# Layer-norm statistics on sums spread over all partitions, the shifts by one fp32r product, folded identities, and three pieces of work put elsewhere in their queues

## The edit

The sum and square sum of a norm become one 512-column fp32 product by the ones matrix each, so that every partition has all tokens' sums in PSUM at once. The diagonals, the spreads and the 128x4 block go. All statistics are now 128x512: ACT squares the mean (`squared_mean`), DVE does `-m*m+eps`, variance, reciprocal and one Newton step on 512 columns, with `minus_mean` of chunks 0 and 1 between. `minus_mean` takes the sum from PSUM times -1/D. The shift product takes `sum_high`, a copy of `ln_sum` rounded to fp32r: DVE makes it in norms 0 and 2, ACT in norm 1. Two sums of products by the halves of the identity become one product by a folded half (`fold`, `fold_gates`, made by DVE in the columns of `par` that held the position embeddings). `split(w+2)` moves ahead of the wait for the residual, and each later split of the loop behind the addition of its round. The split of tile W_OUT[1] goes from POOL to DVE. Bank 6 of pack 0 is copied ahead of the rounding of chunk 1.

```diff
-SIDE_ON_ACT = {0: ((0, 5),), 1: ((0, 6), (0, 7)), 2: ((1, 1),), 5: ((1, 4), (1, 5)), 6: ((1, 6),), 8: ((1, 7),)}
+SIDE_ON_ACT = {0: ((0, 5),), 1: ((0, 7),), 2: ((1, 1),), 5: ((1, 4), (1, 5)), 6: ((1, 6),), 8: ((1, 7),)}
@@ POOL
-            for k in range(44, 49):
+            for k in range(44, 48):
                 split(k)
@@ PE
             for n in range(2):
-                mm(TB[n][:, 0:HALF], hidden[n], ident[:, 0:HALF], True, False)
-                last = mm(TB[n][:, 0:HALF], hidden[n], ident[:, HALF:P], False, True)
+                last = mm(TB[n][:, 0:HALF], hidden[n], fold)
...
-                        mm(TB[2][:, at], tokens, par[0:GATE_ROWS, C_ID:C_ID + 24], True, False)
-                        last = mm(TB[2][:, at], tokens, par[0:GATE_ROWS, C_ID + GATE_LOW:C_ID + GATE_ROWS], False, True)
+                        last = mm(TB[2][:, at], tokens, fold_gates)
...
             def shift(sem, n):
                 pe.wait_ge(sem, n)
-                mm(X[0][:, :], ones[:, :], ln_sum).then_inc(S("shift_done"), 1)
+                mm(X[0][:, :], ones_r[:, :], sum_high[:, :]).then_inc(S("shift_done"), 1)
             def token_mean(n):
-                to_tokens(X[0], ln_sum).then_inc(S("mean_sum"), 1)
+                mm(X[0][:, :], ones[:, :], ln_sum).then_inc(S("mean_sum"), 1)
             def token_var(n, sqs):
-                to_tokens(TB[2], sqs).then_inc(S("var_sum"), 1)
+                mm(TB[2][:, :], ones[:, :], sqs).then_inc(S("var_sum"), 1)
...
-                shift(*after("half_summed", 2 * layer, KC // 2))
+                shift(*after("half_summed", 2 * layer, KC // 2 + 2))
...
-                ple_pack(layer, 0, range(2, 3))
-                spread_mean(n, diag_d)
-                ple_pack(layer, 0, range(3, 4))
-                spread_dev(n)
-                ple_pack(layer, 0, range(4, 8))
+                ple_pack(layer, 0, range(2, 8))
...
-            shift(S("first_summed"), C_FIRST + 1)
+            shift(S("first_summed"), C_FIRST + 2)
...
-            gemm(Idx(W_CONV + 42), Idx(G_CONV + 42), between={3: lambda: spread_mean(1, c_diag_d), 7: lambda: spread_dev(1)})
+            gemm(Idx(W_CONV + 42), Idx(G_CONV + 42))
@@ ACT
+            def squared_mean(n):
+                act.wait_ge(*after("mean_sum", n, 1))
+                f(part, X[0][:, :], ACT.Square, scale=1.0 / D).then_inc(S("ln_step"), 1)
             def deviation(n):
-                f(dev, var, ACT.Sqrt).then_inc(S("ln_root"), 1)
+                f(X[2][:, :], var, ACT.Sqrt).then_inc(S("ln_root"), 1)
...
                 square(n_ln, KC - 1, ln_sq[1], KC - 2)
+                squared_mean(n_ln)
                 ple_out(layer, 0, 0)
...
+                    if j == 1:
+                        ple_out(layer, 0, 6)
...
             with act.Fori(0, 2) as i:
                 conv_slots(i, False)
+            act.wait_ge(S("first_summed"), C_FIRST + 1)
+            f(sum_high[:, :], ln_sum, ACT.Copy).then_inc(S("first_summed"), 1)
             act.wait_ge(*after("shift_done", 1, 1))
@@ DVE
+            def minus_mean(j):
+                stt(chunk(Y, j), X[0][:, :], -1.0 / D, chunk(Y, j), op0=ALU.mult, op1=ALU.add).then_inc(S("less_mean"), 1)
...
+            def statistics(n):
+                dev, step = X[2][:, :], S("ln_step")
+                dve.wait_ge(*after("centred", n, KC))
                 dve.wait_ge(*after("ln_step", n, 1))
+                ts(part, part, -1.0, EPS, ALU.mult, ALU.add).then_inc(step, 1)
+                minus_mean(0)
                 dve.wait_ge(*after("ln_step", n, 2))
                 dve.wait_ge(*after("var_sum", n, 1))
+                stt(var, TB[2][:, :], 1.0 / D, part, op0=ALU.mult, op1=ALU.add).then_inc(S("var"), 1)
+                minus_mean(1)
                 dve.wait_ge(*after("ln_root", n, 1))
                 dve.reciprocal(dev, dev).then_inc(S("ln_guess"), 1)
+                tt(part, var, dev, ALU.mult).then_inc(step, 1)
+                stt(part, part, -0.5, dev, op0=ALU.mult, op1=ALU.mult).then_inc(step, 1)
+                stt(dev, part, 1.5, dev, op0=ALU.add, op1=ALU.mult).then_inc(S("dev_ready"), 1)
...
+                split(Idx(w + 2))
                 for n in range(2):
                     dve.wait_ge(S(f"res_landed{n}"), 16 * (layer + 1))
                 with dve.Fori(0, KC // 4) as i:
                     for k in range(2):
-                        split(Idx(w + 2 + k, 2, i))
                         out_chunk(Idx(w + k, 2, i), Idx(g + k, 2, i), i * 2 + k)
...
                         tt(ln_sum, ln_sum, chunk(Y, i * 2 + k), ALU.add).then_inc(S("half_summed"), 1)
+                        split(Idx(w + 3 + k, 2, i))
+                dve.wait_ge(*after("half_summed", n_ln, KC // 2))
+                dve.tensor_copy(sum_high[:, :], ln_sum).then_inc(S("half_summed"), 2)
...
-                split(Idx(w + 10))
                 out_chunk(Idx(w + 8), Idx(g + 8), 8)
...
+            dve.wait_ge(S("w_split"), W_OUT[1])
+            split(Idx(W_OUT[1]))
             gate_c(KC - 2)
```

More of the change, by code:

```diff
@@ L183, in build @@
         Z = sb("Z", [P, (KC - 2) * T + BLOCKS * NEAR_COLS])
+        tmp_at = nc.sbuf_base
         tmp = sb("tmp", [P, 2688])
@@ L266, in build @@
         ln_sq = [tmp[:, 0:T], tmp[:, T:2 * T]]
-        ln_shift = diag_d = tmp[:, 2 * T:3 * T]
+        ln_shift = tmp[:, 2 * T:3 * T]
         ln_sqs = tmp[:, 3 * T:4 * T]
+        part, var = ln_sq
         UW = T + CONV_K - 1
-        ln_sum = diag_r = tmp[:, 2 * UW + 2 * T:2 * UW + 3 * T]
+        ln_sum = tmp[:, 2 * UW + 2 * T + 4:2 * UW + 3 * T + 4]
+        sum_high = rounded("sum_high", tmp_at, 2 * UW + 2 * T + 4, T)
         U = [tmp[:, n * UW:(n + 1) * UW] for n in range(2)]
         conv_sg = tmp[:, 2 * UW:2 * UW + T]
-        c_shift = c_diag_d = tmp[:, 2 * UW + T:2 * UW + 2 * T]
+        c_shift = tmp[:, 2 * UW + T:2 * UW + 2 * T]
         c_sq = [Z[:, 12 * T:13 * T], Z[:, 13 * T:14 * T]]
@@ L1114, in load_root_table @@
             def load_root_table():
-                f(stat[:, 3 * NT:4 * NT], ones[:, 0:NT], ACT.Sqrt)
+                f(bias[:, 0:NT], ones[:, 0:NT], ACT.Sqrt)
+            def squared_mean(n):
+                act.wait_ge(*after("mean_sum", n, 1))
+                f(part, X[0][:, :], ACT.Square, scale=1.0 / D).then_inc(S("ln_step"), 1)
             def deviation(n):
-                var, dev = stat[:, 2 * NT:3 * NT], stat[:, 3 * NT:4 * NT]
                 act.wait_ge(*after("var", n, 1))
-                f(dev, var, ACT.Sqrt).then_inc(S("ln_root"), 1)
+                f(X[2][:, :], var, ACT.Sqrt).then_inc(S("ln_root"), 1)
             def second_part(layer):
@@ L1256, in _ @@
             square(1, KC - 1, c_sq[1], None)
+            squared_mean(1)
             deviation(1)
@@ L1393, in _ @@
                     dve.tensor_copy(vc4[:, :, :].rearrange("p g d -> p (g d)"), TB[2][:, 0:GROUPS * P]).then_inc(S("cmp_ready"), 1)
+                if i == 9:
+                    dve.wait_ge(S("hidden_summed"), 1)
+                    tt(fold_gates, ident[0:GATE_ROWS, 0:GATE_ROWS - GATE_LOW], ident[0:GATE_ROWS, GATE_LOW:GATE_ROWS],
+                       ALU.add).then_inc(S("masks_ready"), 1)
                 if 10 <= i:
@@ L1666, in add_last, with over_deviation @@
                 tt(sqs, sqs, sq, ALU.add).then_inc(S("sq_summed"), 1)
[L1668 to L1678, removed]
+            def minus_mean(j):
+                stt(chunk(Y, j), X[0][:, :], -1.0 / D, chunk(Y, j), op0=ALU.mult, op1=ALU.add).then_inc(S("less_mean"), 1)
+            def over_deviation(n, j):
+                dve.wait_ge(*after("less_mean", n, j + 1))
+                tt(chunk(Y, j), chunk(Y, j), X[2][:, :], ALU.mult).then_inc(S("normed"), 1)
+            def statistics(n):
+                dev, step = X[2][:, :], S("ln_step")
+                dve.wait_ge(*after("centred", n, KC))
                 dve.wait_ge(*after("ln_step", n, 1))
-                stt(off, mean, -1.0, mean, op0=ALU.mult, op1=ALU.mult).then_inc(step, 1)
+                ts(part, part, -1.0, EPS, ALU.mult, ALU.add).then_inc(step, 1)
+                minus_mean(0)
                 dve.wait_ge(*after("ln_step", n, 2))
-                ts(off, off, EPS, None, ALU.add).then_inc(step, 1)
-                dve.wait_ge(*after("ln_step", n, 3))
                 dve.wait_ge(*after("var_sum", n, 1))
-                stt(var, TB[2][:, 0:NT], 1.0 / D, off, op0=ALU.mult, op1=ALU.add).then_inc(S("var"), 1)
-                dve.wait_ge(*after("centred", n, KC))
-                spread(diag_of_mean, mean).then_inc(S("diag_d"), 1)
+                stt(var, TB[2][:, :], 1.0 / D, part, op0=ALU.mult, op1=ALU.add).then_inc(S("var"), 1)
+                minus_mean(1)
                 dve.wait_ge(*after("ln_root", n, 1))
@@ L1690, in statistics @@
                 dve.wait_ge(*after("ln_guess", n, 1))
-                stt(rr, dev, -0.5, dev, op0=ALU.mult, op1=ALU.mult).then_inc(step, 1)
+                tt(part, var, dev, ALU.mult).then_inc(step, 1)
```

(20 more changed lines are left out.)

17 lines of the change are left out of this document (8 added, 9 removed).

## The program it belongs to

```python
def _layernorm(x, g, b):
    xf = x.astype(jnp.float32)
    mu = jnp.mean(xf, axis=-1, keepdims=True)
    var = jnp.mean(jnp.square(xf - mu), axis=-1, keepdims=True)
    return ((xf - mu) * lax.rsqrt(var + LN_EPS) * g + b)
...
for i in range(DEPTH):
...
    x = _layernorm(DEEPNORM_ALPHA * x + y, post_ln_g[i], post_ln_b[i])
    x = x + (p[i] @ ple_w[i]) * jax.nn.sigmoid(x @ ple_gate_w[i])
```

## Where the time went without the edit

| | |
|---|---|
| median of 3 runs | 2109.95 us (2109.76 to 2110.11) |
| the profiled execution | 2109.43 us, its span 2107.8 us |
| PE busy | 2100.7 us (100% of the span), 10540 matmul records |
| DVE, ACT, POOL busy | 59%, 39%, 17% |
| chain that ended last | PE 96% |
| DMA | 213.63 MB, mean 101 GB/s |

### One profiled run, no edit

How to read it: one execution, slowest core, us unless ns; L and a number is a source line. 1 busy time by engine, 2 the same in 40 slices (tenths; PEclk the granted TensorE clock), 3 DMA queues, 4 the chain that set the end, 5 groups by cost and what they waited for, 6 DMA issues and landing times.

```text
span 2107.8 us, 28778 instructions
## 1 busy us (share of the span) xinstructions
PE 2100.7 (100%) x10540; PEld 1743.7 (83%) x10540; DVE 1253.4 (59%) x2105; ACT 817.5 (39%) x1041; POOL 365.1 (17%) x194
## 2 busy tenths in 40 slices
PE   9999999999999999999999999999999999999999
PEld 7888888888888888888788888888888888887888
DVE  5224575665755746356733588888888873467332
ACT  4224464564654657123722322222223441227221
POOL 0000000000000004000400034444757430004000
PEclk9999999999999999999999999999999999999999
DMA  8222222122122123322233322222222243222331
GB/s 317 81 100 80 81 81 80 63 77 80 63 97 80 60 80 127 129 93 100 88 122 124 135 97 86 97 100 100 100 97 86 97 169 110 87 93 80 137 113 69
DMA packets 33028, 213.63 MB, mean 101 GB/s; under 512 B 3904, under 2 KB 4176, under 8 KB 9408
## 3 DMA queue, kind: packets, MB, share of 16 engines
q1 hardware_dynamic: 28224, 189.54, 25.6%
q0 software_dynamic: 4448, 22.72, 2.7%
q10 hardware_dynamic: 288, 0.52, 0.1%
HBM read 204.39 MB, written 8.39 MB: 101 GB/s over the span
## 4 chain that ended last, share of the span: by engine, by line
PE 96%; DVE 1%; POOL 1%; ACT 1%; issue 0%; DMA 0%; DVEq 0%; ACTq 0%
PE G L488 89%; PE X L488 5%; PE T L488 1%; POOL a_lo L418 1%; PE T L670 1%; DMA Y<-xT_in 0%; DVE a_lo L1293 0%; DVE Y L1884 0%; ACT Z L1091 0%; PE T L791 0%; ACT Y L1163 0%; ACT a_hi L899 0%; DVE w_lo L1288 0%; PE T L796 0%; ACT w_hi L895 0%
## 5 line engine op out<-in xcount | busy, mean ns | idle before, releaser
L488 PE MATMUL G<-a_hi,w_hi 128*128 128x512 f32 (+1 forms) x2780 | 1087.3, 391 | 1.6 <-DVE w_lo L1288 0.6
L488 PE MATMUL G<-a_lo,w_hi 128*128 128x512 f32 (+1 forms) x2780 | 1078.3, 389 | 0.0
L488 PE MATMUL G<-a_hi,w_lo 128*128 128x512 f32 x2764 | 1074.3, 389 | 0.0
L895 ACT ACTIVATE w_hi<-w_raw 128x2048 fp32r<-128x2048 f32 x174 | 333.4, 1916 | 966.5 <-PE G L488 953.6
L1288 DVE TENSOR_TENSOR w_lo<-w_raw,w_hi 128x2048 fp32r<-128x2048 f32 x127 | 294.8, 2321 | 642.1 <-ACT w_hi L895 637.4
L488 PEld LDWEIGHTS G<-a_hi,w_hi 128*128 128x128 f32 x2780 | 522.4, 188 | 112.3 <-DVE w_lo L1288 2.2
L488 PEld LDWEIGHTS G<-a_lo,w_hi 128*128 128x128 f32 x2780 | 522.5, 188 | 107.2 <-issue 1.2
L488 PEld LDWEIGHTS G<-a_hi,w_lo 128*128 128x128 f32 x2764 | 519.3, 188 | 106.8 <-issue 0.2
L1859 DVE SCALAR_TENSOR_TENSOR T<-tmp,par,T 128x512 f32<-128x512 f32 x464 | 306.9, 751 | 0.0
L432 POOL TENSOR_TENSOR w_lo<-w_raw,w_hi 128x2048 fp32r<-128x2048 f32 x46 | 212.3, 4616 | 240.5 <-ACT w_hi L895 240.5
L400 POOL TENSOR_TENSOR a_lo<-Y,a_hi 128x512 fp32r<-128x512 f32 x32 | 44.2, 1403 | 368.1 <-ACT a_hi L899 367.8
(11 more groups left out here) (262 smaller groups left out, 1639.4 us busy)
## 6 DMA issues: line engine op xcount, KB each, us to landing
w_raw<-wall_in SPq DMA_DIRECT2D x174, 1024.0 KB, 4.8
Y<-w_in POOLq DMA_DIRECT2D x2, 2048.0 KB, 16.0
Y<-xT_in POOLq DMA_DIRECT2D x4, 1024.0 KB, 8.1
x_residual<-Y POOLq DMA_DIRECT2D x16, 256.0 KB, 3.7
Y<-x_residual POOLq DMA_DIRECT2D x4, 1024.0 KB, 5.6
out<-Y POOLq DMA_DIRECT2D x15, 256.0 KB, 3.7
w_raw<-wall_in SPq DMA_DIRECT2D x12, 256.0 KB, 7.7
Z<-xT_in SPq DMA_DIRECT2D x6, 512.0 KB, 9.3
```

What stands on the lines that cost most here:

```text
L488: return pe.matmul(o, l, r, start=start, stop=stop)
L895: f(w_hi[:, w.slot, :], w_raw[:, w.slot, :], ACT.Copy).then_inc(S("w_hi"), 1)
```

## Timing with the edit

The edit cost 1.0% of the run time.

The changed kernel takes 2130.59 us (median of four runs, 2130.13 to 2137.67), the one before 2110.03 beside it: a ratio of 1.0102, 95% interval 1.0083 to 1.0122, 1% slower. The forecast was 2126.5, so its direction and range held, but 4.1 us are missing from its sum. Some executions of most of these kernels, the one before among them, take about 7 us longer (the 2137.67 is one), and no run here shows why, so medians are compared. The profiled execution took 2130.87 us, 21.4 more than the one before.

A forecast was written before the change was run, and what follows sets the result against it. PE's list of products plus its waits was taken to bound the kernel; terms -1.4 -1.9 +9.8 +4.4 -1.7 +8.4 -1.1 gave +16.5 on 2109.43, 2125.9, with 0.5 for the median 2126.5 us; range 2115.5 to 2136.

The forecast's parts named there:

- Folds and the moved splits: Folded identities halve fp32 products on the chain, -1.4 us; earlier split(w+2) and W_OUT[1] split on DVE remove waits, -1.1.
- norm 1's statistics: Norm 1: two spreads go, sums become two 512-column fp32 products; PE waits for none of it, -1.7 us.
- the two short waits: PE's waits of 0.6 us on a split (`w_lo`) and 0.5 on an `out_chunk`, forecast to go with the moved splits.
- The shift waits: PE stands before the shift for `sum_high`: DVE's copy in norms 0 and 2, +9.8 us; ACT's in norm 1, +4.4.
- Rival 3: The shift does not wait because copies are done before PE arrives; the 14.2 us go; chance 0.08.
- The shift product: In all three norms the shift product falls from 0.86 to 0.23 us, -1.9 in all.
- The tails: Norms 0 and 2, statistics to first gate product: wide reciprocal, bank 7 stand and POOL's lock delay it, +8.4 us.
- Rival 1: The 512-column reciprocal is one pass of 0.7 us, so the tails give -1.7 for +8.4, 2116.4 us; chance 0.10.
- the walk: Step-by-step timing of norm 0's statistics: first `over_deviation` at 1011.7, PE stands 4 us ahead of bank 7.
- Rival 2, the clock: PE's clock falls at five new stands, up to 2.6 us each; two or three give 2132 to 2135; chance 0.16.
- the rows of the start: First 24 records after idling took 216 ns each, later ones 109; such a fall costs up to 2.6 us.

The follow-up runs named there:

- first experiment: The changed kernel with DVE's copy `sum_high` of norms 0 and 2 moved ahead of the split of tile w+10; 2117.5 us.
- all three shifts relieved: The changed kernel with DVE's `sum_high` copy ahead of the split of tile w+10 (norms 0, 2) and norm 1's copy made by POOL; 2111.82 us.
- second experiment: The changed kernel with norm 1's shift again an fp32 product of `ln_sum`, without ACT's copy; 2125.63 us.
- PE was kept busy: The changed kernel with unread products in PE's list, 20 ahead of each shift and 12 ahead of bank 7 of pack 0; 2124.71 us.

## Looking back

### Why the prediction was right, and by what it was short

*Folds and the moved splits* (-1.4, -1.1): the first shift is reached 2.0 us earlier, and from norm 1's shift to norm 2's it is 2.7 less, where norm 1's statistics (-1.7) and the second of the two short waits lie. Together -4.7 for the forecast -4.2, and the two rows are gone. Right, as far as the traces go; no run undid these parts one by one.

*The shift waits* (+9.8, +4.4): 9.4 and 4.4, on the copies named. Right. The cause is shown: the copy moved ahead of the split (first experiment), or made by POOL instead of behind ACT's rounding and `silu_z` (all three shifts relieved), leaves PE no wait. The second experiment does not tell the copy's place from the copy itself, as it has none. Rival 3 (no wait) is out.

*The shift product* (-1.9): it gave 0.5. In norm 0 it takes 0.50 on the chain, as it also does with 1.00 granted where PE was kept busy and then waited a moment; in norms 1 and 2 it takes 0.80, on the lower clock. Where PE does not wait first it is 0.23, as forecast.

*The tails* (+8.4): +7.5. The reciprocal was priced at 4.1 us by the slope of two narrow rows and takes 3.37, 6.6 ns a column, so the first `over_deviation` came earlier than the walk had it, and the stand at bank 7 was 2.9 us, not 4. The split of pack 1 was locked for 1.0 us (1.3 forecast). Rival 1 is out. The Trainium skill (VectorE: DVE Perf Modes, the fixed hardware budget) has the reciprocal's divide repeated eight times, an estimate of 4.3 us; the row of 3.37 is below that and decides. One link of this step was wrong though its number held: unless the clock is low in pack 1, it is not PE's own work on pack 1 that sets the gate pair but DVE's list, as the 27.31 and 27.32 show. At full clock the reciprocal is worth 2.7 us of this (27.33 to 24.65) and POOL's lock 1.0 (27.33 to 26.29); if the two add, which no run tested, they are the whole tail.

*Rival 2, the clock* (0.16): this is the step that failed: the sum had no term for the clock. It took the stands as costing their own length, and put the fall aside because "the stands are short". All three shift stands, of 4.4 to 4.7 us, were followed by products at 1.2 GHz, 4.8 us in all, and the busy products remove it. That is the size that rival 2 was given for "two or three" stands (2132 to 2135 with the reciprocal at 4.1); the result lies a little below, as the tails cost less. Behind the two stands at bank 7 the clock fell too, which cost 0.7 us in norm 0 and nothing in norm 2. The Trainium skill (TensorE: Matmul & The Clock Gate, the HAM clock gate) ties the clock to PE's recent activity; this trace agrees, with 0.50 granted at 926 to 928 us.

*The total.* 21.0 us read from the trace for the forecast 16.5: the clock (4.8) and the shift product (1.4) came out dearer, the tails (0.9), the folds and moved splits with norm 1 (0.5) and the stands (0.3) cheaper. So the forecast is as near as it is partly because errors of both signs met.

### What to carry to other kernels

Where a kernel is bound by PE, look at what stands ahead of any new copy or rounding that a product waits for: 0.43 us of work cost 4.7 us of PE for its place in DVE's list. A stand of PE costs its length and often slow products behind it, here after every stand of 4.4 us or more, after most of 2.87 and after none of 1.4; price the second by the rows of the start, and look for it in the granted clock of narrow windows, since the page's slices hide it. Fewer instructions are no gain where they are wide: 128x4 steps with two more products were cheaper than 128x512 steps on a path that PE waits for, while in norm 1, where PE waits for none of it, the wide form made PE's list shorter (read from the chain; no run tested it alone).

### What was not expected of the hardware

The same stand does not always give the same clock. After 2.87 us at bank 7 of norm 0 the changed kernel went on at 1.2 GHz (0.60 and 0.55 granted in the next two windows of 4 us), the kernel with all shifts relieved at full speed (1.00); in norm 2 of that same execution a stand of 2.87 us was followed by 0.57. Of the ten stands of 2.87 us in the five kernels that have them, eight were followed by a lower granted clock. Why two were not stays open. After stands of 1.4 us (without the reciprocal) no fall was seen.

```profile
1016.00:1020.00 4.00, 2.44 (x6) 0.60 0.00 0
1020.00:1024.00 4.00, 3.91 (x11) 0.55 0.58 176
```

```profile
1015.00:1019.00 4.00, 3.72 (x15) 1.00 0.60 227
...
1915.00:1919.00 4.00, 3.13 (x7) 0.57 0.00 0
```

The first fence is the changed kernel, the second the one with all shifts relieved.
